# Six accumulator banks shared out as three and three instead of two and four, in a hybrid decoder layer on eight cores

## The chip, the cores and the metric

The kernel runs on the eight NeuronCores of one Trainium2 chip. Each core computes one sequence of the batch and no core talks to another. The metric is the device time of the slowest core, in microseconds. Before the change its median over three runs is 1093.27 us (1092.79 to 1093.44).

## The reference

One layer over x of 8 x 2048 x 1024, float32. The parts that matter here:

```python
h = rmsnorm(x, pre_mix_norm_w) * (1 + sc_m) + sh_m          # sc, sh, g = silu(c) @ w_ada + b_ada
proj = h @ w_in                                             # 1024 -> 3592 columns
qkv, z, a, b, s_b, s_c, s_h = split(proj)                   # q, k, v, z: 4 heads x 128; s_*: 512 each
qkv = silu(causal_depthwise_conv(qkv, dn_conv_w))           # width 4
g, beta = -exp(a_log) * softplus(a + dt_bias), sigmoid(b)
o = gated_delta_rule(l2norm(q), l2norm(k), v, g, beta)      # S = exp(g)(I - beta k k^T) S + beta k v^T
o_dn = rmsnorm(o, dn_norm_w) * silu(z)
y_sc = s_b * causal_depthwise_conv(s_c * s_h, sc_conv_w)    # width 3
x = x + g_m * rmsnorm(concat(o_dn, y_sc) @ w_out, post_mix_norm_w)
x = x + g_f * rmsnorm(relu(h2 @ w_ff1) ** 2 @ w_ff2, post_ffn_norm_w)
```

## The kernel before, in words

The kernel is written in Bass, with one hand-made instruction stream for each engine and explicit semaphores. Weights are bf16 and matmuls accumulate in PSUM in float32.

**Two phases.** Phase A is the mixer, phase B the MLP. Phase A follows a list `OA`, made on the host by the planner `order_a()`. The list has one entry for each step of each kind of work, in one common order, and each engine's program walks through the same list and issues what is its own. So the order on every engine is fixed by the list, and an instruction that waits holds up all that is behind it on its engine. Phase B follows the list `OB`.

**The projection's units.** Tokens are taken in four groups of 512 (16 tiles of 128). A unit is eight matmuls of 128x512 that fill one PSUM bank (line 790), issued in two halves of four, in two neighbouring ticks of the planner. There are 12 units "q" for each group (q, k and v by 128 columns), 4 units "z", and 12 units "sc" (three parts of four). The output projection has the units "op" (line 802), two for each tile. Small jobs take a bank in the same rotation: the decay logits ("gates", line 773), the sums of squares ("ssq", line 810), the cumulative sums ("gb", lines 816 and 817) and the modulation vectors ("ada", lines 714 and 718). Call this rotation the ring. `RING` numbers its fills; fill n takes `pbanks[n % 2]` and waits, in `fill()`, until the reader of fill n-2 is done. The reader of a q unit is ScalarE: a copy (line 1031) and a scaling by the last tap (line 1035), after which the bank is free. VectorE then adds three taps (line 1250), ScalarE takes the tanh (line 1038) and VectorE the product (line 1257). The readers that free a z unit and the three parts of an sc unit are lines 1267, 1073, 1276 and 1289; that of an op unit is line 1299.

**The delta rule.** Each tile goes through 25 steps (`DN_STEPS`), most of which are four small matmuls into one bank and a read of that bank by ScalarE or VectorE; the next step of the tile needs what was read. Step 4 is "kk" (PE line 858, read by DVE line 1319), step 5 "qk" (863, read by 1322), step 6 "x0" (869, read by ACT 1105, and itself waiting for DVE 1328). Steps 7 to 18 invert a triangular matrix by doubling: "y" (lines 878 and 880, read by DVE 1333 and 1335), "x" (889, read by ACT 1110) and "w" (895, read by ACT 1112). Steps 19 to 21 are "s1" (905, read by DVE 1345), "pr" (912, read by ACT 1115), "o" (918 and 919) and "s3" (923, read by DVE 1355). At most three tiles are under way at once (`NSET`). Two fills keep their bank over several steps: "gr" from step 1 to 3, and "o" from step 21 to 23. The other four banks, `PD`, serve these steps. The class `Banks` gives them out in the planner, first in, first out; a step for which too few banks are empty is not planned in that tick, and the next candidate is tried. On the chip, `bank(m)` waits until the former user of the bank has been read.

**The planner.** Each tick of `order_a` places at most half a unit, and at most two delta-rule steps (three after the last projection unit). Rounds r = 0 to 3 project group r while the tiles of group r-1 go through the delta rule; the last round, r = 4, has only op units and the last tiles ("the drain"). In round 0 no delta-rule step can run.

**Phase B** uses `pbanks[0]` and `[1]` for the first MLP matmul and `[2]` to `[5]` for the second, before and after the change. Two more banks, `ptb`, hold transposes in both phases.

Of the kernel before, what the change touches and what calls it, by code (L numbers as in the profile page):

```python
# [37 lines left out]
DN_STEPS = 25  # L38
GATE_STEP = 23
NSET = 3  # L40
NPD = 4

START = 0.6
CHAIN = 0.75
# [34 lines left out]
class Ticks:  # L79
# [3 lines left out]
    def __init__(self):  # L83
        self.parts = [{}, {}, {}]
        self.now = 0
        self.small = set()
# [49 lines left out]
class Banks:  # L136


    def __init__(self):
        self.empty = [(b, None) for b in range(NPD)]  # L140
        self.held = {}
# [183 lines left out]
RING = {}  # L325
# [3 lines left out]
RING_USER = {n: key for key, n in RING.items()}  # L329
# [29 lines left out]
def build_program():  # L359
# [29 lines left out]
    with st:  # L389
# [29 lines left out]
        pbanks = [st.enter_context(nc.psum_tensor("pb%d" % i, [128, 512], F32)) for i in range(6)]  # L419
        pbanks = [t[:, :] for t in pbanks]  # L420
        ptbs = [st.enter_context(nc.psum_tensor("ptb%d" % i, [128, 1024], BF16)) for i in range(2)]
        ptbs = [t[:, :] for t in ptbs]
        PD = pbanks[2:6]


        ident = AP_.alloc(256)
# [107 lines left out]
        def sem(name):  # L534
            return st.enter_context(nc.semaphore(name))
# [10 lines left out]
        ada_dve = sem("ada_dve")  # L546
# [59 lines left out]
        ada_after = np.cumsum([ADA_INC[j // 2] for j in range(12)]).tolist()  # L606
# [5 lines left out]
            return RING_DONE[(kind, idx, part)]  # L612

        def ring_bank(kind, idx, part):
            return pbanks[RING[(kind, idx, part)] % 2]

        def pre_of(kind, idx):
            return PRE[PRE_USE[(kind, idx)] % NPRE]
# [20 lines left out]
        def set_bank(t, m):  # L639
            return PD[PD_USE[(t, m)][0]]  # L640

# [43 lines left out]
        def pe_program(pe):  # L685
            def fill(kind, idx, part):
                n = RING[(kind, idx, part)]
                if n - 2 < 4:
                    pe.wait_ge(ada_dve, ada_after[n - 2])
                    return pbanks[n % 2]  # L690
                was, j, at = RING_USER[n - 2]
                if was == "q":
                    pe.wait_ge(tap_act, j + 1)
                elif was == "z":
                    pe.wait_ge(zg_dve, j + 1)
                elif was == "sc":
                    pe.wait_ge((sc_act, sc_ch, sc_dve)[at], j + 1)
                elif was == "op":
                    pe.wait_ge(yo_dve, 2 * j + at + 1)
                elif was == "ada":  # L700
                    pe.wait_ge(ada_dve, ada_after[j])
                else:
                    pe.wait_ge(sm_act, SM_AT[(was, j)])
                return pbanks[n % 2]

            def ada(j, ps):
                stg = wst[j] if j < 4 else wst2[j % 2]
# [45 lines left out]
            for kind, idx, part, step in OA:  # L753
                if kind == "ht" and step == 0:
# [5 lines left out]
                    for a in range(2):  # L760
                        for kc in range(8):
                            at = (kc % 4) * 256 + a * 128
                            i = pe.transpose(ptbs[kc // 4][:, at:at + 128], XN[a][:, kc * 128:(kc + 1) * 128], ident)
                    i.then_inc(ht_pe, 1)
                elif kind == "gates":
                    pe.wait_ge(hT_act, 8 * (idx + 1))
                    pe.wait_ge(hT_dve, 8 * (idx + 1))
                    if idx == 0:
                        pe.wait_ge(gate_in, 16)
                    ps = fill(kind, idx, part)  # L770
                    for t in range(GT):
                        for kc in range(8):
                            i = pe.matmul(ps[:, t * 8:t * 8 + 8], lhsT=hTs[idx][:, kc, t * 128:(t + 1) * 128], rhs=wgate_s[:, kc, :], start=(kc == 0), stop=(kc == 7))
                    i.then_inc(ring_pe, 1)
                elif kind in ("q", "z", "sc") and step < 2:
# [6 lines left out]
                    if step == 0:  # L782
                        if g == 0 and c == 0:
                            pe.wait_ge(win_in[sl], 16)
                        ps = fill(kind, idx, part)
                    ps = ring_bank(kind, idx, part)
                    for kc in range(4 * step, 4 * step + 4):
                        lhsT = hTs[g][:, kc, c * 128:(c + 1) * 128] if kind == "z" else win_s[sl][:, kc, c * 128:(c + 1) * 128]
# [4 lines left out]
                elif kind == "op" and step < 2:  # L793
                    if step == 0:
                        if idx == 0:
                            pe.wait_ge(wout_rdy, 2)
                        pe.wait_ge(*act_mark(idx, "oc"))
                        pe.wait_ge(sc_dve, 4 * (idx // GT + 1))
                        fill(kind, idx, part)
                    ps = ring_bank(kind, idx, part)  # L800
                    for kc in range(4 * step, 4 * step + 4):
                        i = pe.matmul(ps, lhsT=ocatT[:, kc, idx * 128:(idx + 1) * 128], rhs=wout_s[:, kc, part * 512:(part + 1) * 512], start=(kc == 0), stop=(kc == 7))  # L802
# [131 lines left out]
            for kind, i0, i1, i2 in OB:  # L934
                if kind == "lnb" and i2 == 7:
                    lnb(i0)
                elif kind == "ff1":
                    b, p = i0, i1
                    n, g = b * 4 + p, b // 4
# [37 lines left out]
        def act_program(act):  # L977
# [21 lines left out]
            for kind, idx, part, step in OA:  # L999
# [20 lines left out]
                elif kind == "gates":  # L1020
                    act.wait_ge(ring_pe, ring_done(kind, idx, part))
                    if idx >= 1:
                        act.wait_ge(gb_pool, GBP * (idx - 1) + 9)
                    act.copy(out=gx, in_=ring_bank(kind, idx, part)[:, 0:32]).then_inc(sm_act, 1)
                elif kind == "q":
                    c = idx % 12
# [657 lines left out]
```

## Time and profile before

| | |
|---|---|
| median of three runs | 1093.27 us (1092.79 to 1093.44) |
| the profiled execution, its own time | 1094.21 us |
| its span, slowest core (core 4) | 1092.1 us |
| spans of the eight cores | 1081.1 to 1092.1 us |
| PE / DVE / ACT / POOL busy, share of the span | 82% / 52% / 44% / 19% |
| round 0 (units of q alone) | about 58 to 112 us |
| rounds 1, 2 and 3 | about 112 to 526 us |
| the drain | about 526 to 616 us |
| phase B | about 616 to 1092 us |

PE is TensorE, DVE VectorE, ACT ScalarE, POOL GpSimd. An engine's idle time is named after the instruction that ended it: "PE pb L790 <- ACT arena L1035" is time in which PE stood before a matmul of line 790 until the ScalarE instruction of line 1035 was done. PEclk is the granted TensorE clock as a share of 2.4 GHz, so 0.50 is 1.2 GHz throughout a stretch.

### The profile page before, as it was taken

The page shows a single profiled execution, that of the slowest core. Times are in us where ns is not written, and L with a number is a line of the kernel's source. Part 1 is how long each engine was busy: PE and PEld are TensorE (multiplying, and loading weights), DVE is VectorE, ACT ScalarE, POOL GpSimd, SP SyncE. Part 2 cuts the span into 40 slices and gives each one's busy share as a digit, 9 for nine tenths or more (in the row PEclk, how much of TensorE's full clock was granted, in tenths as well). Part 3 has the DMA queues.
Part 4 walks back from the last instruction along what each step waited for, and adds up shares of the span by engine and source line. Part 5 has one row for each costly group of instructions (what it writes and reads, how often), then busy time and mean ns, then how long its engine had stood idle before and what let it go on. Part 6 is the DMA issues. An engine that isn't in the chain of part 4 may idle for free.

```text
span 1092.1 us, 21853 instructions; the slowest of 8 cores (1081.1 to 1092.1 us)
## 1 busy us (share of the span) xinstructions
PE 890.9 (82%) x7024; PEld 555.6 (51%) x7024; DVE 568.5 (52%) x1030; ACT 476.7 (44%) x1115; POOL 210.3 (19%) x481
## 2 busy tenths in 40 slices
PE   0166687786787887779878899999999999999996
PEld 0132354443443544445544566666665666666663
DVE  1057578674785776776674333535353534333323
ACT  1266466744766554555556323233323232232311
POOL 5022333421223122242321100101000000000000
PEclk9998789997898998999979999999999999999998
DMA  9999447336001002221960870202020201001000
GB/s 172 181 184 149 59 87 126 49 79 90 28 21 39 2 2 40 40 40 14 156 104 2 145 126 1 78 1 78 2 77 2 79 1 59 20 34 45 1 40 38
DMA packets 45324, 67.90 MB, mean 62 GB/s; under 512 B 4000, under 2 KB 33824, under 8 KB 45216
## 3 DMA queue, kind: packets, MB, share of 16 engines
q0 software_dynamic: 35424, 38.82, 25.2%
q1 hardware_dynamic: 9792, 27.70, 7.6%
q8 instruction: 61, 1.00, 0.4%
q14 instruction: 47, 0.39, 0.1%
HBM read 96.93 MB, written 8.39 MB: 96 GB/s over the span
## 4 chain that ended last, share of the span: by engine, by line
PE 62%; issue 11%; DVE 9%; ACT 9%; DMA 5%; POOL 3%; DVEq 1%; ACTq 0%; POOLq 0%
PE pb L954 21%; PE pb L973 15%; PE pb L790 12%; PE pb L802 4%; DMA arena<-w_ada 3%; DVE arena L1250 2%; DMA arena<-w_out 2%; ACT arena L991 1%; ACT arena L988 1%; ACT arena L1035 1%; DVE arena L1355 1%; POOL arena L1426 1%; PE pb L839 1%; ACT arena L1018 1%; PE ptb L744 1%
## 5 line engine op out<-in xcount | busy, mean ns | idle before, releaser
L790 PE MATMUL pb<-arena 128*128 128x512 bf16 x896 | 247.1, 408 | 38.8 <-ACT arena L1035 24.2
L954 PE MATMUL pb<-arena 128*128 128x256 bf16 x2048 | 228.6, 273 | 1.8 <-DVE arena L1299 1.8
L973 PE MATMUL pb<-arena 128*128 128x512 bf16 x1024 | 228.4, 379 | 0.0
L954 PEld LDWEIGHTS pb<-arena 128*128 128x128 bf16 x2048 | 200.3, 98 | 31.8 <-issue 2.2
L1137 ACT ACTIVATE arena<-pb 128x512 f32<-128x512 f32 x128 | 76.4, 597 | 258.1 <-PE pb L954 240.0
L1379 DVE TENSOR_TENSOR arena<-arena 128x512 bf16<-128x512 f32 x128 | 87.6, 691 | 175.6 <-ACT arena L1137 175.6
L973 PEld LDWEIGHTS pb<-arena 128*128 128x128 bf16 x1024 | 99.6, 98 | 110.9
L790 PEld LDWEIGHTS pb<-arena 128*128 128x128 bf16 x896 | 80.7, 102 | 116.3 <-issue 64.7
L1250 DVE SCALAR_TENSOR_TENSOR arena<-arena 128x512 f32<-128x512 f32 x144 | 108.8, 764 | 33.0 <-ACT arena L1035 24.6
L1424 POOL TENSOR_SCALAR arena<-arena 128x1 f32<-128x1 f32 x64 | 14.6, 229 | 483.4 <-DVE arena L1387 193.2
L802 PE MATMUL pb<-arena 128*128 128x512 bf16 x256 | 71.6, 414 | 9.1 <-DVE arena L1295 6.3
L1534 POOL COPY arena<-arena 128x128 bf16<-128x128 bf16 x80 | 31.9, 403 | 114.1 <-PE pb L895 113.8
L1257 DVE SCALAR_TENSOR_TENSOR arena<-arena 128x512 bf16<-128x512 f32 x48 | 33.4, 696 | 19.5 <-ACT arena L1038 18.6
L1213 DVE SCALAR_TENSOR_TENSOR arena<-arena 128x512 f32<-128x512 bf16 x32 | 24.0, 749 | 36.2 <-PE ptb L744 25.3
L1335 DVE TENSOR_TENSOR arena<-pb,arena 128x256 bf16<-128x256 f32 x80 | 33.0, 416 | 17.9 <-PE pb L880 17.8
L1031 ACT COPY arena<-pb 128x512 f32<-128x512 f32 x48 | 28.0, 583 | 30.4 <-PE pb L790 30.3
L802 PEld LDWEIGHTS pb<-arena 128*128 128x128 bf16 x256 | 23.7, 104 | 33.4 <-issue 18.1
L718 PE MATMUL pb<-arena 128*128 128x1 bf16 x256 | 7.7, 164 | 39.7 <-DMA arena<-w_ada 39.7
L1038 ACT ACTIVATE arena<-arena 128x512 f32<-128x512 f32 x48 | 30.5, 635 | 21.4 <-DVE arena L1250 21.2
L1112 ACT CAST arena<-pb 128x256 bf16<-128x256 f32 x96 | 37.4, 389 | 5.0 <-PE pb L895 5.0
L1146 ACT ACTIVATE arena<-pb 128x512 bf16<-128x512 f32 x32 | 18.8, 593 | 47.2 <-PE pb L973 31.9
L1110 ACT CAST arena<-pb 128x256 bf16<-128x256 f32 x80 | 30.5, 381 | 20.1 <-PE pb L889 15.7
(165 smaller groups left out, 1209.7 us busy)
## 6 DMA issues: line engine op xcount, KB each, us to landing
arena<-x SPq DMA_DIRECT2D x32, 512.0 KB, 4.6
arena<-w_ff POOLq DMA_DIRECT2D x16, 1024.0 KB, 18.2
arena<-w_ada POOLq DMA_DIRECT2D x12, 1024.0 KB, 16.3
out<-arena SPq DMA_DIRECT2D x16, 512.0 KB, 2.6
arena<-w_in POOLq DMA_DIRECT2D x7, 1024.0 KB, 72.7
arena<-w_out POOLq DMA_DIRECT2D x2, 1024.0 KB, 15.4
arena<-b_ada SPq DMA_DIRECT2D x4, 256.0 KB, 8.4
arena<-w_post SPq DMA_DIRECT2D x2, 256.0 KB, 13.0
```

Of the source, the lines that this page charges most:

```text
L790: i = pe.matmul(ps, lhsT=lhsT, rhs=rhs, start=(kc == 0), stop=(kc == 7))
L802: i = pe.matmul(ps, lhsT=ocatT[:, kc, idx * 128:(idx + 1) * 128], rhs=wout_s[:, kc, part * 512:(part + 1) * 512], start=(kc == 0), stop=(k ...
L954: i = pe.matmul(pbanks[n % 2][:, j * 256:(j + 1) * 256], lhsT=w[:, kc, c0:c0 + 128], rhs=yT[:, kc, g * 256:(g + 1) * 256], start=(kc == 0) ...
L973: i = pe.matmul(pbanks[2 + 2 * t + nh], lhsT=hidT[b % 2][:, f, t * 128:(t + 1) * 128], rhs=ff2_s[:, fc, nh * 512:(nh + 1) * 512], start=(f ...
L1038: act.activation(out=pre[:, 0:GTOK], in_=acc, func=AF.Tanh).then_inc(tanh_act, 1)
L1112: act.copy(out=half(B.W, k, 1), in_=half_ps(set_bank(t, "w%d" % k)[:, 0:256], k)).then_inc(inc, 1)
L1137: act.activation(out=RT[n % 2], in_=pbanks[n % 2], func=AF.Relu).then_inc(relu_act, 1)
L1250: dve.scalar_tensor_tensor(out=acc, in0=pre[:, j:j + GTOK], scalar=cwt[:, c, j:j + 1], in1=acc, op0=ALU.mult, op1=ALU.add).then_inc((conv0 ...
L1257: dve.scalar_tensor_tensor(out=qkvT[g % 2][:, c, :], in0=pre[:, 0:GTOK], scalar=1.0, in1=acc, op0=ALU.add, op1=ALU.mult).then_inc(qk_dve, 1)
L1335: dve.tensor_tensor(out=by_head(half(B.Y, k, 0)), in0=by_head(half_ps(set_bank(t, "y%d" % k)[:, 0:256], k)), in1=over_heads(half(masks[:, ...
L1379: dve.tensor_tensor(out=hidT[b % 2][:, 2 * p:2 * p + 2, :], in0=RT[n % 2].rearrange("p (j m) -> p j m", j=2), in1=RT[n % 2].rearrange("p ( ...
L1534: pool.tensor_copy(out=by_head(cols_of[0]), in_=over_heads(cols_of[1])).then_inc(inc, 1)
```

## The change

`NPD` goes from 4 to 3, and `PD` becomes `pbanks[3:6]`. The ring takes `pbanks[n % 3]`, and fill n waits for the reader of fill n-3. No instruction on any engine is added or taken away. The planner runs with three banks for the delta rule, so a step that needed the fourth is placed later in the list.

```diff
-NPD = 4
+NPD = 3
...
-        PD = pbanks[2:6]
+        PD = pbanks[3:6]
...
         def ring_bank(kind, idx, part):
-            return pbanks[RING[(kind, idx, part)] % 2]
+            return pbanks[RING[(kind, idx, part)] % 3]
...
             def fill(kind, idx, part):
                 n = RING[(kind, idx, part)]
-                if n - 2 < 4:
-                    pe.wait_ge(ada_dve, ada_after[n - 2])
-                    return pbanks[n % 2]
-                was, j, at = RING_USER[n - 2]
+                if n - 3 < 4:
+                    pe.wait_ge(ada_dve, ada_after[max(n - 3, 2)])
+                    return pbanks[n % 3]
+                was, j, at = RING_USER[n - 3]
...
-                return pbanks[n % 2]
+                return pbanks[n % 3]
```

## Rows read from the trace of the kernel before

**Rows 1.** Busy time by stage; PEclk, DMA share and GB/s last.
```profile
58.00:112.00 54.00, 32.48 (x192) 14.42 (x192) 37.18 (x59) 32.82 (x62) 17.60 (x36) 0.86 1.11 161
112.00:257.00 145.00, 110.52 (x1112) 68.08 (x1113) 99.79 (x185) 86.10 (x221) 45.85 (x103) 0.90 0.49 80
257.00:390.00 133.00, 104.32 (x886) 58.61 (x884) 92.16 (x170) 80.89 (x210) 32.22 (x83) 0.90 0.11 28
390.00:526.00 136.00, 111.83 (x896) 61.41 (x896) 97.37 (x172) 72.53 (x187) 40.43 (x89) 0.95 0.23 35
526.00:616.00 90.00, 70.95 (x596) 40.32 (x596) 53.66 (x110) 49.66 (x152) 24.75 (x44) 0.91 0.56 84
```

**Rows 2.** Waits of PE, 55 to 616 us: total, times, longest.
```profile
PE pb L790 <- ACT arena L1035: 24.2, 15, 3.1
PE pb L869 <- DVE arena L1328: 20.4, 12, 2.9
PE pb L810 <- ACT arena L1035: 11.0, 6, 3.3
...
PE pb L790 <- DVE arena L1267: 6.3, 3, 2.7
...
PE pb L714 <- ACT arena L1035: 0.3, 1, 0.3
```

**Rows 3.** Waits of PE in round 0, 58 to 112 us.
```profile
PE pb L790 <- ACT arena L1035: 12.4, 5, 3.1
...
PE pb L810 <- ACT arena L1035: 1.7, 2, 1.2
```

**Rows 4.** Timeline of round 0: start, us, engine, idle time before in brackets.
```profile
82.54 4.44 PE L790 MATMUL pb<-arena 128*128 128x512 bf16 x12 [2.56 <-ACT arena L1035]
...
86.11 0.59 ACT L1031 COPY arena<-pb 128x512 f32<-128x512 f32 x1 [2.58 <-PE pb L790]
...
87.52 1.60 DVE L1250 SCALAR_TENSOR_TENSOR arena<-arena 128x512 f32<-128x512 f32 x2 [1.53 <-ACT arena L1035]
...
98.43 5.13 PE L790 MATMUL pb<-arena 128*128 128x512 bf16 x12 [3.07 <-ACT arena L1035]
...
102.20 0.59 ACT L1031 COPY arena<-pb 128x512 f32<-128x512 f32 x1 [2.79 <-PE pb L790]
...
103.61 0.75 DVE L1250 SCALAR_TENSOR_TENSOR arena<-arena 128x512 f32<-128x512 f32 x1 [1.74 <-ACT arena L1035]
```

**Rows 5.** A short stretch of round 0 by busy time; the clock is third from last.
```profile
98.40:103.20 4.80, 4.77 (x12) 1.73 (x13) 3.47 (x6) 1.63 (x3) 0.56 (x3) 0.50 1.14 155
```

**Rows 6.** Timeline, rounds 1 to 3: first and last ring wait answered by a waiting reader.
```profile
134.48 1.86 PE L790 MATMUL pb<-arena 128*128 128x512 bf16 x4 [2.71 <-DVE arena L1267]
...
140.40 0.58 ACT L1031 COPY arena<-pb 128x512 f32<-128x512 f32 x1 [0.64 <-PE pb L790]
...
472.05 1.87 PE L790 MATMUL pb<-arena 128*128 128x512 bf16 x4 [2.77 <-ACT arena L1035]
...
476.00 0.69 DVE L1289 TENSOR_TENSOR arena<-pb,arena 128x512 bf16<-128x512 f32 x1 [1.70 <-PE pb L790]
```

**Rows 7.** Timeline: first late delta-rule fill and the read it would need.
```profile
131.16 0.55 PE L863 MATMUL pb<-arena 128*128 128x128 bf16 x7
...
131.66 0.68 DVE L1319 TENSOR_TENSOR arena<-pb,arena 128x512 bf16<-128x512 f32 x1
```

**Rows 8.** Timeline: the largest one, at 278.44, and what follows it.
```profile
278.44 0.28 PE L895 MATMUL pb<-arena 128*128 128x64 bf16 x4
...
280.71 0.38 ACT L1112 CAST arena<-pb 128x256 bf16<-128x256 f32 x1
...
282.86 0.34 PE L810 MATMUL pb<-arena 128*128 128x1 bf16 x8 [1.96 <-ACT arena L1035]
```

**Rows 9.** Timeline: the last one, in the drain.
```profile
579.60 0.39 PE L905 MATMUL pb<-arena 128*128 128x128 bf16 x4
580.10 0.38 ACT L1112 CAST arena<-pb 128x256 bf16<-128x256 f32 x1
```

## The prediction

> **What bounds the kernel now.** I read the page's busy times first, then busy time by stage, then the waits of TensorE (PE), and last the timeline around single waits. Phase B (616 to 1092 us) has the same banks and order afterwards, so all must happen between 58 and 616 us. There PE is busy for 60% of round 0 (32.48 of 54 us), 76 to 82% of rounds 1 to 3 and 79% of the drain, DVE for 60 to 72% and ACT for 53 to 61% [rows 1]. No engine is full: the fixed order and its waits set the time, with PE nearest to its limit except in round 0, where DVE is busier than PE.
>
> PE's waits between 55 and 616 us come in two kinds. Those of the ring are waits for a reader of the fill two before: before line 790 for lines 1035 (24.2 us) and 1267 (6.3), before line 810 for line 1035 (11.0), and thirteen smaller ones down to 0.3 us before line 714. These sixteen rows of the view sum to 59.0 us [rows 2]. Of these 14.1 us lie in round 0 [rows 3], 44.5 in rounds 1 to 3, 0.4 in the drain. The other kind are waits for a tile's own chain, such as line 869 for 1328 (20.4 us) [rows 2]; no bank cures them.
>
> A wait of PE costs time only if someone then waits for PE. In round 0 this shows twice: PE stands 2.56 us for line 1035, then ACT stands 2.58 us for PE, and DVE 1.53 us for ACT; again 3.07, 2.79 and 1.74 us [rows 4]. That is the ping-pong of two banks.
>
> **Part 1, the ring gets a third bank.** For each ring fill I compared the end of the read of the fill three before with the time at which PE was ready. Of 173 fills none would have waited; so the whole 59 us of PE's standing is removed at first order. What that is worth I take from the reader of the unit that had waited: the smaller of PE's wait and of that reader's own idle time before it, where PE ended that. In round 0 this gives 2.5 and 2.8 us in the two places of [rows 4] and 0.6 at one ssq, together 5.8 us. DVE regains less, 1.53 + 1.74 = 3.3 us, and DVE has 37 us of work in the stage. I take 4 us of gain, bounds 3.3 and 5.8. In rounds 1 to 3, 24 ring waits are answered in this way, from 0.64 us (a q unit that had waited at 134.48) to 1.70 us (at 472.05) [rows 6]; the smaller values sum to 16.3 us, 37% of the 44.5. Bounds: nothing, if the lead of PE is lost at the next wait for a chain, and 44.5, if all of it is kept. I take 16.3, the value that is nearest to rows. The drain has nothing to gain: 0.4.
>
> **Part 2, the delta rule loses a bank.** Before, none of the 396 reused fills of `PD` waited for a bank; the smallest margin was 0.1 us. I replayed the given order of fills over three banks. The bank is then mostly that of the fill three before, and in 147 of about 400 cases of the fill two before, because "gr" and "o" hold one over several steps. With the times of this trace, 61 of 395 fills start before their bank would have been read. The first is the "qk" of tile 1 at 131.4 us, whose bank line 1319 is still reading until 132.3: 1.0 us late [rows 7]. The largest is the "w" of tile 5 at 278.4, for a read by line 1112 that ends at 281.1: 2.7 us [rows 8]. The last is at 579.6, for a read that ends at 580.5: 0.9 us [rows 9]. Together 35.9 us: none in round 0, 29.1 in rounds 1 to 3, 6.7 in the drain. Behind a late fill stand, on PE, the next half unit of the projection and the other tiles' steps, and for these ACT and DVE wait.
>
> What is passed on? Below: nothing, where PE would have stood a little later anyway. So at 278: PE stands 2.7 us there, but its wait of 1.96 us at 282.86 goes [rows 8], and 0.8 is left. Above: all 35.9, and more if PE arrives earlier than now at these fills. I use the share measured for the ring, 37%: 13.1 us of loss.
>
> **Part 3, the list.** In the list of before, the fourth bank is needed at just two steps, the "x" and "w" of step 14 of tile 3 and of tile 7, each while another tile holds "gr" and a third holds "o". The planner will put them off by one or two ticks. Rounds 2 and 3 start q units only when tiles 3 and 7 have passed step 21, so a slip can show there; a tick is about 1.8 us (225 ticks in the 414 us of rounds 1 to 3). The ends of rounds 1 and 2 have five and two ticks without a unit to take it up. Bounds 0 and 4 us; I take 1. The start (fill 4 waits for the third modulation vector's read) costs nothing: `gates` waits for VectorE work queued behind all four vectors. DMA: no DMA issue moves past another; the w_ada loads wait for ring units and shift with them, and DMA is below half busy in rounds 1 to 3 [rows 1]. In round 0 it is full, but the view of PE's waits has none for a DMA after 55 us.
>
> **Sum.** -4 - 16.3 + 13.1 + 1 = -6.2 us. The profiled execution took 1094.21 us (span 1092.1 and 2.1 around it), which gives 1088.0; the median of the runs is 0.9 us lower, so 1087.1 us for a median. What this kernel's measurement can tell from no change is about 0.2%, 2.2 us.
>
> **The clock.** PE's granted clock in rounds 0 to 3 is 0.86, 0.90, 0.90 and 0.95 [rows 1], that is, part of the time at 1.2 instead of 2.4 GHz. With 28, 20, 20 and 10% of the stages at the lower level this is 84 us. After the standing of 3.07 us the next twelve matmuls ran at 1.2 GHz, 0.427 us each [rows 4, 5]. My sum leaves the clock as it is, since waits are removed at one place and added at another. The Trainium skill, "TensorE: Matmul & The Clock Gate", section "A second HAM failure mode: psum-queue depth-cycling", says that a kernel which cycles through PSUM banks with small idles between groups makes the clock go back and forth and loses throughput. The trace agrees as far as it shows both levels; by that rule the sum would be lower if standing falls in all, and would stay if the delta rule's new waits make up for it.
>
> **The rivals.**
>
> *Slower: the delta rule's three banks bind.* Its fills are short (0.28 us for four matmuls of "w") and their readers stand in queues of ACT and DVE behind reads of 0.6 to 0.7 us. If 80% of the lateness is passed on, Part 2 costs 28.7 instead of 13.1 us: 1087.1 + 15.6 = 1102.7 us. With the other terms kept it decides from a share of 54%: 19.3 of 35.9 us. For it: 12 of the late fills stand in the drain, where three tiles step in every tick and there is nothing to gain, and a PE that no longer waits at the ring reaches these fills sooner. Against it: 52 of the 61 are late by at most 1.0 us, and the chain waits of 20.4 us can swallow some. The Trainium skill, "Perfetto Trace Analysis", section "Optimizing Tensor Performance", says that independent matmul groups should rotate through different banks so that the read of one overlaps the next group's matmuls; read for the delta rule it speaks for this rival, read for the ring against it.
>
> *No change: the wait only changes its place.* ACT and DVE serve both rotations in one queue each. Where they lag, PE stands at the next thing it needs, whichever bank is free, as at 278 us. Then rounds 1 to 3 come out even, round 0 gives 4, the drain takes about 2.5 and the list 1: -0.5 us, 1092.8 us.
>
> *More: the clock comes back too.* 84 us at the lower level do the work of 42. If the ring's shorter standing gives back a quarter of that, 10.5 us more are gained: 1076.6 us. Against it: the lateness of Part 2 brings standing back.
>
> **How the numbers follow.** Forecast 0.42 (a gain of 2.2 to 12 us), slower 0.28, no change 0.20, more 0.10. The predicted time is that of the forecast, 1087.1 us; its own range is 1081 to 1091. The range for 8 in 10 reaches to both outer rivals, 1077 to 1102 us. Faster by over 0.2%: 0.42 + 0.10 = 0.52; within: 0.20; slower: 0.28.
>
> **What would show each step.** Part 1 is right if the rows of PE before lines 790 and 810 for line 1035 (35.2 us now) fall under 5 us, and if in round 0 ACT's line 1031 no longer waits 2.6 to 2.8 us for PE, with line 816 of the first group (114.9 us now) reached about 4 us earlier. Part 2 is right if PE gets new waits before lines 895, 863, 858 and 905 for lines 1112, 1110, 1322 and 1355 of 15 to 40 us in all, and if the drain, 90 us now, gets 2 to 3 us longer. Part 3 is right if rounds 2 and 3 begin with the same distance to the steps of tiles 3 and 7. It is wrong in sign if PE's waits between 58 and 616 us don't fall, or if rounds 1 to 3 (414 us now) get longer.

## The result and the profile after

| | before | after |
|---|---|---|
| median | 1093.36 us (1092.79 to 1095.13, 4 runs) | 1084.49 us (1081.27 to 1085.87, 4 runs) |
| ratio | | 0.9912 (0.9886 to 0.9938) |
| the profiled execution, its own time | 1094.21 us | 1083.5 us |
| its span, slowest core | 1092.1 us (core 4) | 1082.0 us (core 5) |

The kernel became 8.9 us faster by the medians, 9.6 us by the ratio. In a second comparison, on the chip of e1 to e3, the ratio was 0.9925 (0.991 to 0.9939), 8.2 us. The brackets behind ratios are 95% intervals. The ratios leave out executions in which the cores of a die ran at a lower granted clock, and microseconds below are such a ratio times the median of before, about 1092 us.

Waits of PE between 55 and 610 us in the kernel after: total, times, longest.

```profile
PE pb L869 <- DVE arena L1328: 23.1, 12, 3.6
...
PE pb L802 <- DVE arena L1295: 8.0, 1, 8.0
PE pb L895 <- ACT arena L1110: 7.7, 11, 2.3
PE pb L895 <- DVE arena L1322: 7.2, 5, 2.4
...
PE pb L895 <- ACT arena L1112: 5.3, 4, 2.3
PE pb L863 <- DVE arena L1355: 4.7, 5, 2.1
...
PE pb L790 <- ACT arena L1035: 2.7, 3, 1.1
...
PE pb L810 <- ACT arena L1035: 0.7, 2, 0.4
```

Against [rows 2], PE's waits before lines 790 and 810 for line 1035 fell from 35.2 to 3.4 us. New waits for readers of the delta rule's banks came up, most of them before lines 895 and 863. With the smaller rows before lines 858, 869, 880, 889, 905 and 918 they come to 38.5 us.

**Where the time went.** The next table gives the length of each stage in us, from the first matmul of line 773 of one round to that of the next (round 0 ends at the first matmul of line 816; the drain runs from the last matmul of line 790 to the last of line 802). Each boundary is the median of its times on the eight cores, and a length is the difference between two such boundaries. It is from one profiled execution of each kernel, so differences under about 1 us should not be read. The kernels of the experiments are in it too.

| kernel | round 0 | round 1 | round 2 | round 3 | drain | phase B |
|---|---|---|---|---|---|---|
| before | 55.3 | 138.6 | 130.7 | 137.0 | 89.1 | 477.6 |
| after | 50.7 | 134.6 | 132.5 | 132.8 | 89.7 | 477.7 |
| after, second time | 50.7 | 134.9 | 132.2 | 132.3 | 90.4 | 477.7 |
| e1: ring 2, delta rule 3 | 55.5 | 143.3 | 132.9 | 137.4 | 89.5 | 477.7 |
| e2: the list alone | 54.6 | 138.1 | 131.8 | 136.7 | 88.5 | 477.7 |
| e3: round 0 alone | 50.7 | 138.4 | 130.7 | 136.2 | 88.7 | 477.7 |
| e4: bank given back in the drain | 50.7 | 135.2 | 132.6 | 132.6 | 87.0 | 477.7 |
| e5: ring 4, delta rule 2 | 50.7 | 153.5 | 140.3 | 140.4 | 103.1 | 477.7 |
| e6: 6, then 3/3, then 2/4 | 50.5 | 136.3 | 132.3 | 132.1 | 87.1 | 477.7 |
| e7: after, w_out sooner | 50.6 | 135.9 | 128.3 | 132.6 | 91.8 | 477.6 |
| e8: e4 and e7 together | 50.7 | 134.3 | 127.8 | 133.0 | 87.2 | 477.7 |
| e9: before, w_out sooner | 55.0 | 143.3 | 124.6 | 136.7 | 87.2 | 477.7 |
| e10: before, standing filled | 51.8 | 138.7 | 129.1 | 136.7 | 87.7 | 477.7 |
| e11: e1, standing filled | 51.3 | 140.9 | 133.2 | 136.4 | 89.7 | 477.7 |

So the gain lies in rounds 0, 1 and 3 (4.6, 4.0 and 4.2 us), while round 2 got 1.8 us longer (1.5 in the second execution) and the drain 0.6 (1.3).

The busy times of the slowest core by stage, rounds 0 to 3 and the drain, PEclk third from last (here round 0 ends at the next line 773). First the kernel before (core 4):

```profile
58.90:115.80 56.90, 33.35 (x197) 15.29 (x198) 37.18 (x59) 36.08 (x67) 18.54 (x40) 0.83 1.10 161
115.80:254.90 139.10, 107.55 (x1074) 65.86 (x1075) 98.34 (x180) 81.05 (x208) 44.91 (x99) 0.92 0.47 77
254.90:388.60 133.70, 105.46 (x891) 59.06 (x889) 92.32 (x172) 81.94 (x217) 32.22 (x83) 0.89 0.12 30
388.60:524.40 135.80, 111.28 (x921) 61.65 (x919) 97.84 (x173) 71.81 (x187) 40.42 (x89) 0.95 0.22 33
524.40:614.40 90.00, 72.46 (x608) 40.95 (x608) 53.79 (x110) 50.12 (x153) 24.75 (x45) 0.91 0.56 84
```

Then the kernel after (core 5):

```profile
60.40:112.00 51.60, 32.28 (x196) 15.20 (x197) 36.53 (x59) 35.72 (x67) 23.23 (x40) 0.81 1.12 164
112.00:246.20 134.20, 102.88 (x1071) 63.93 (x1072) 98.46 (x180) 81.28 (x205) 45.18 (x98) 0.96 0.52 84
246.20:379.00 132.80, 100.72 (x895) 57.63 (x892) 92.62 (x174) 83.53 (x219) 32.42 (x84) 0.94 0.14 31
379.00:513.50 134.50, 113.06 (x922) 61.86 (x920) 97.72 (x173) 73.11 (x187) 41.28 (x89) 0.94 0.24 36
513.50:604.20 90.70, 70.73 (x608) 39.62 (x604) 53.75 (x110) 50.01 (x152) 24.07 (x44) 0.96 0.54 81
```

On these two cores the same matmuls keep PE busy for 102.88 instead of 107.55 us in round 1, for 100.72 instead of 105.46 in round 2 and for 70.73 instead of 72.46 in the drain, where the granted clock rose from 0.92, 0.89 and 0.91 to 0.96, 0.94 and 0.96. PE's time without a matmul, stage length less busy time, fell by 4.2 us in round 0 (56.9 - 33.35 = 23.55, now 19.32), stayed in round 1 (31.6, now 31.3) and rose by 3.8 us in round 2 (28.2, now 32.1). Rounds 0 and 3 had no higher clock (0.83 to 0.81, 0.95 to 0.94).

These two fences compare different cores, so here are the medians of all eight, from the first matmul of line 773 to the last of line 802. "Standing" is the time without a matmul.

| kernel | PE busy | PE standing | clock, rounds 0 to 3 and drain |
|---|---|---|---|
| before | 426.1 | 124.9 | 0.84, 0.92, 0.91, 0.94, 0.92 |
| after | 418.3 | 122.3 | 0.84, 0.94, 0.92, 0.95, 0.96 |
| after, second time | 419.6 | 121.6 | 0.83, 0.94, 0.92, 0.95, 0.96 |
| e1: ring 2, delta rule 3 | 423.8 | 133.5 | 0.83, 0.91, 0.95, 0.96, 0.98 |
| e2: the list alone | 425.0 | 124.5 | 0.84, 0.93, 0.90, 0.94, 0.96 |

PE's standing fell by only 2.6 to 3.4 us in all, though its waits for readers of the ring fell by 54 us (57.9 to 4.2, medians of the cores): other waits took their place. Its busy time, for the same matmuls, fell by 6.5 to 7.8 us: most of the gain on PE's own timeline is faster matmuls, while the prediction's sum counted standing alone. Over all cores the clock rose in round 1 and in the drain, and hardly in round 2. The rise in round 1 goes with the ring's third bank: e1, without that bank, does not have it (0.91). The rise in the drain does not: e1 and e2 have it too, with two banks for the ring, and e2 has the old banks throughout.

A few rows of the timeline of round 0 after, which answer to [rows 4]:

```profile
92.41 4.44 PE L790 MATMUL pb<-arena 128*128 128x512 bf16 x12
...
96.62 0.56 ACT L1031 COPY arena<-pb 128x512 f32<-128x512 f32 x1
...
97.92 1.02 PE L790 MATMUL pb<-arena 128*128 128x512 bf16 x4 [1.07 <-ACT arena L1035]
...
102.56 0.59 ACT L1031 COPY arena<-pb 128x512 f32<-128x512 f32 x1
```

Twelve matmuls take 4.44 us here too, part of them at 1.2 GHz, but they start without a wait: the third bank is filled while ACT still works. In round 0 ACT's line 1031 stands for PE once, for 3.2 us at the first unit, instead of three times, 8.2 us. The ping-pong is gone, the slow units are not.

### The profile page after: what moved, and what is told of

Read it like the earlier page. It is cut to its first block, busy times and chain, and to the rows that moved or that the text cites. A ratio compares the mean times of both kernels' runs of the same rounds, so it can differ in the third digit from the quotient of the medians.

```text
span 1082.0 us, 21854 instructions; the slowest of 8 cores (1074.3 to 1082.0 us)
## 1 busy us (share of the span) xinstructions
PE 880.5 (81%) x7024; PEld 551.0 (51%) x7024; DVE 568.1 (53%) x1030; ACT 479.8 (44%) x1115; POOL 215.7 (20%) x481
## 4 chain that ended last, share of the span: by engine, by line
PE 61%; issue 12%; ACT 9%; DVE 9%; DMA 5%; POOL 3%; DVEq 1%; ACTq 0%; POOLq 0%
PE pb L954 21%; PE pb L973 16%; PE pb L790 11%; PE pb L802 4%; DMA arena<-w_ada 4%; DVE arena L1250 2%; DMA arena<-w_out 2%; ACT arena L991 2%; ACT arena L988 1%; PE pb L895 1%; POOL arena L1426 1%; PE pb L839 1%; DVE arena L1355 1%; PE ptb L744 1%; ACT arena L1018 1%
## 5 line engine op out<-in xcount | busy, mean ns | idle before, releaser
L790 PE MATMUL pb<-arena 128*128 128x512 bf16 x896 | 242.4, 404 | 2.7 <-ACT arena L1035 2.7
L973 PE MATMUL pb<-arena 128*128 128x512 bf16 x1024 | 228.4, 379 | 0.0
L790 PEld LDWEIGHTS pb<-arena 128*128 128x128 bf16 x896 | 81.2, 102 | 75.2 <-issue 22.1
L802 PE MATMUL pb<-arena 128*128 128x512 bf16 x256 | 68.1, 401 | 8.5 <-DVE arena L1295 8.0
L895 PE MATMUL pb<-arena 128*128 128x64 bf16 x384 | 27.0, 193 | 25.0 <-ACT arena L1110 7.7
L1112 ACT CAST arena<-pb 128x256 bf16<-128x256 f32 x96 | 36.8, 384 | 9.1 <-PE pb L895 9.0
L1457 POOL COPY arena<-arena 128x3 f32<-128x3 f32 x48 | 17.4, 363 | 112.6 <-ACT arena L1031 111.5
L802 PEld LDWEIGHTS pb<-arena 128*128 128x128 bf16 x256 | 23.5, 102 | 31.3 <-issue 13.8
```

Of the source, the lines that this page charges most:

```text
L790: i = pe.matmul(ps, lhsT=lhsT, rhs=rhs, start=(kc == 0), stop=(kc == 7))
L895: i = pe.matmul(half_ps(ps[:, h * 64:(h + 1) * 64], k), lhsT=B.Y[:, hs], rhs=half(B.W[:, hs], k, 1))
L973: i = pe.matmul(pbanks[2 + 2 * t + nh], lhsT=hidT[b % 2][:, f, t * 128:(t + 1) * 128], rhs=ff2_s[:, fc, nh * 512:(nh + 1) * 512], start=(f ...
L1112: act.copy(out=half(B.W, k, 1), in_=half_ps(set_bank(t, "w%d" % k)[:, 0:256], k)).then_inc(inc, 1)
```

## The experiments

The edits of e1 to e6 are shown in short form; the kernels that ran write the same with a table of banks by stage. Each ratio is against the kernel before on the same chip: e1 to e3 on one chip, e4 to e7 on a second, e8 and e9 on a third, e10 and e11 on a fourth.

### e1: only the loss

```diff
-NPD = 4
+NPD = 3                      # list and delta rule as after the change
-        PD = pbanks[2:6]
+        PD = pbanks[3:6]     # ring stays n % 2, bank 2 idle
```

> Only the loss: the delta rule gets three banks and the list planned for three, the ring keeps two, and one bank lies idle. By the prediction's terms (13.1 us of passed-on lateness and 1 us for the list) the time goes from 1093.4 to about 1107 us, with new waits of PE before lines 895, 863, 858 and 905. The rival 'the wait only changes its place' expects the lateness to be swallowed by PE waits that were there anyway: within 2 us of before, 1092 to 1095 us. The rival 'three banks bind' expects 1115 us or more.

Measured: 1.0086 (1.0064 to 1.0108), 9.4 us slower. Waits of PE, 55 to 640 us:

```profile
PE pb L790 <- ACT arena L1035: 20.8, 12, 3.1
...
PE pb L895 <- ACT arena L1110: 8.7, 11, 2.3
PE pb L810 <- ACT arena L1035: 7.9, 8, 3.3
...
PE pb L895 <- ACT arena L1112: 4.5, 4, 2.3
PE pb L895 <- DVE arena L1322: 4.5, 3, 2.4
...
PE pb L863 <- DVE arena L1355: 4.0, 5, 2.1
```

The new waits are there. Counted as for the kernel after they come to 30.7 us, and the ring's waits for line 1035 fell from 35.2 to 28.7 us at the same time: a part of what the delta rule's banks cost is taken from the ring's standing. That is the rival's mechanism at work in part, but not to the point where nothing is left. The loss is 9.4 us of the 35.9 us of lateness, 26%, where the prediction had 37%. It lies mostly in round 1 (138.6 to 143.3 us). The second comparison of the kernel after was on the same chip (0.9925). The difference is what the ring's third bank is worth once the delta rule has three: 1.61%, 17.6 us (give or take 3). From e1 to the kernel after PE's standing falls by 11.2 to 11.9 us and its busy time by 4.2 to 5.5 (medians of the cores).

### e2: only the list

```diff
-        if len(fills) > len(self.empty):
+        if len(fills) > len(self.empty) - 1:     # planned for three, given out from four
```

> Only the list: steps are placed as if the delta rule had three banks, but on the chip it has four and the ring two, as before. The prediction's third term was 1 us of loss (bounds 0 and 4): 1094.4 us. A rival reading is that the changed order itself brings part of the gain: then this run is 1 to 4 us below before, and stands out in round 1, where 13 ticks differ.

Measured: 0.9998 (0.9988 to 1.0009). The list changes as foreseen: the two steps 14 come two ticks later, the order of steps differs over 15 ticks in round 1's end and three in round 2's, and tiles 3 and 7 still pass step 21 in the same tick. It is worth nothing that these runs can tell.

### e3: the third bank in round 0 alone

```diff
+    # ring: n % 3 until the first delta-rule step, n % 2 from then on
+    # delta rule: banks 2 to 5; its first use of bank 2 waits for the ring's last reader there
```

> The ring has three banks only until the first tile of the delta rule starts; from then on two and four, with the list of before. The prediction gave round 0 4 us (3.3 to 5.8): 1089.4 us, with all of it between 59 and 115 us. The rival is that a lead won in round 0 is given back at the next fixed chain (the w_out load behind the last modulation vector, or the start of a round): then 1092 to 1093.5 us.

Measured: 0.9973 (0.996 to 0.9986), 2.9 us faster. Round 0 takes 50.7 us as in the kernel after, 4.6 us less than before; by the timed runs 1.5 to 4.4 us of it reach the end.

### The kernel after once more

> The changed kernel once more, on the same chip as the three others, for the differences between them: 1084.5 us. Every theory expects the same.

Measured: 0.9925 (0.991 to 0.9939), 8.2 us faster.

### e4: the bank given back in the drain

```diff
+        if r == NGR:
+            banks.empty += [(2, None)]           # ring: n % 2 from here on
```

> The changed kernel, but from the start of the drain the ring uses two banks and the delta rule four. The drain grew by 0.6 us on the median core where the prediction had 2.5 us of loss. If that 0.6 is the banks' price, this run is 0 to 1 us below the changed kernel (0.991 to 0.993 of before) and its drain is back to 89.1 us. The rival is that the drain's late fills cost what was predicted and something else hid it: then the drain falls by 2 us or more.

Measured: 0.9901 (0.9886 to 0.9915). The drain takes 87.0 us, 2.7 us less than in the kernel after (3.4 less than in its second execution), where the prediction had 2.5 us of loss for the drain. By the ratios the run is 2.6 us below the second comparison of the kernel after, with intervals that overlap a little. The rival of this expectation holds: the price was there, and something else hid it. The busy time of the drain in this kernel (core 4):

```profile
513.00:600.10 87.10, 70.42 (x608) 39.17 (x604) 53.66 (x110) 49.65 (x152) 24.68 (x44) 0.94 0.57 85
```

Before the change the drain ran at 0.91 with PE busy for 72.46 us, here at 0.94 with 70.42 us busy, with the same banks in the drain and the same order of its steps. It is not e4's alone: e2, e9 and e10, whose drains have the old banks and the old order too, took 88.5, 87.2 and 87.7 us against 89.1 before. So up to 2 us between the drains of before and after are not the banks. They go with the clock (0.92 before and 0.96 in e2, medians of the cores); what raised it there no run shows.

### e5: four banks for the ring, two for the delta rule

```diff
-NPD = 4
+NPD = 2                                          # PD = pbanks[4:6], ring n % 4
```

> One step further the same way: four banks for the ring, two for the delta rule, the list planned for two. If the ring's wait is spent with the third bank (its waits for line 1035 fell from 35.2 to 3.4 us), the fourth bank brings nothing, and the delta rule's loss of 9.4 us for its first bank is followed by a larger one: 20 to 60 us slower than the changed kernel, 1.01 to 1.05 of before. The rival, that the banks are symmetric and each for the ring is worth what it costs, expects 0.98 to 1.00 of before.

Measured: 1.0371 (1.0353 to 1.039), 48.7 us slower than the kernel after (0.9925). Round 0 stays at 50.7 us. Of the waits of PE, 55 to 650 us:

```profile
PE pb L869 <- DVE arena L1328: 31.3, 13, 4.0
...
PE pb L880 <- DVE arena L1355: 11.7, 11, 2.0
...
PE pb L895 <- ACT arena L1101: 7.1, 9, 1.3
```

The second of these rows is now a "y" of one tile waiting until the state update of another has been read. Of the three splits tried, three and three is the best, and the loss on this side (48.7 us) is five to six times that on the other (8.2 to 9.6 us).

### e6: banks by stage

```diff
+    # ring: n % 6 in round 0, n % 3 in rounds 1 to 3, n % 2 in the drain
```

> Banks by stage: six for the ring in round 0, where the delta rule doesn't run, three and three in rounds 1 to 3, two and four in the drain. If DVE and the depth of the buffers in memory limit round 0 once the third bank is there, its length stays at 50.7 us and the run equals the one with the drain's bank given back (0.991 to 0.993 of before). If banks still limit round 0, it becomes shorter than 50.7 us by 1 us or more.

Measured: 0.9902 (0.9889 to 0.9915), the same as e4, with a round 0 of 50.5 us. Three banks are enough there.

### e7: w_out loaded sooner

```diff
-            if ada and n % 7 == 4:
+            if ada and n % 6 == 4:               # on the kernel after the change
```

> The changed kernel with the eight modulation jobs every 6 ticks instead of every 7, so that the load of w_out, which is issued behind the last of them, starts some 7 ticks sooner. In the changed kernel PE stands 8.0 us before the first op unit (6.3 before the change), at a fixed 23 us behind the last modulation job. If this chain is why round 2 got no shorter (132.5 us, 130.7 before), the wait before line 802 goes, and the run is 4 to 8 us below the changed kernel: 0.984 to 0.988 of before. If round 2 is bound by the delta rule's banks, the time stays within 1.5 us of the changed kernel.

Measured: 0.9896 (0.9881 to 0.991), 3.2 us below the second comparison of the kernel after, less than expected, and the two intervals touch. The wait before the first op unit fell from 8.0 to 1.4 us:

```profile
PE pb L912 <- DVE arena L1345: 2.0, 1, 2.0
PE pb L802 <- DVE arena L1295: 1.4, 1, 1.4
```

Round 2 fell by 4.2 us to 128.3 us. In the table the drain is 91.8 instead of 89.7 us, but the drain's length taken core by core has the medians 90.6 and 90.2 us, so no loss there is shown.

### e8: the two follow-ups together

The edits of e4 and e7.

> The changed kernel with both follow-ups: two and four banks in the drain, and the modulation jobs every 6 ticks. Apart they are 0.9901 and 0.9896 of before, where the changed kernel is 0.9912 to 0.9925. If they act at different places (the drain gets 2.7 to 3 us shorter, round 2 gets 4 us shorter) they add up: 0.986 to 0.988 of before, 1076 to 1078 us. If round 2's gain is given back by the drain's clock, as it seems with the sooner w_out alone (drain 91.8 instead of 89.7 us), the run equals the better of the two, 0.989 to 0.990.

Measured: 0.9832 (0.9794 to 0.987), median 1075.4 us, the fastest kernel here: 18 us faster than before (14 to 22). The drain is 87.2 us and round 2 127.8 us, so the two act at different places. Two gains that add up were to give 0.986 to 0.988; the measured ratio is lower than that, with an interval that reaches into it.

### e9: w_out sooner with the old split

```diff
-            if ada and n % 7 == 4:
+            if ada and n % 6 == 4:               # on the kernel before the change
```

> The kernel before (two and four banks) with the modulation jobs every 6 ticks: what the sooner w_out is worth without the third bank. PE stood 6.3 us before the first op unit. If the fixed chain behind w_out swallowed the third bank's gain in round 2, then with the chain out of the way round 2 is longer with two banks (more than 128.3 us, the changed kernel's with the same list) by 1 us or more: here 128.5 to 131 us. If the third bank is worth nothing in round 2 in any case, round 2 is 126 to 128 us here and the run is 2 to 5 us below before.

Measured: 0.9961 (0.9941 to 0.9981), and round 2 took 124.6 us, shorter than with three and three (128.3 us). So the idea that the w_out chain swallowed the third bank's gain in round 2 falls: in round 2 the exchange of a bank brings nothing, with the chain or without it. But round 1 took 143.3 us here, 4.7 us more than in the kernel before and 7.4 more than with three and three (e7). More modulation jobs in a given time means more fills in the ring. PE's waits for readers of the ring in round 1 are 22.1 us here, 16.4 before and 2.6 in e7 (medians of the cores), which fits a ring of two banks that can't take them in time. Rounds 1 and 2 together are 269.3 us before, 267.9 here, 267.1 after and 264.2 in e7.

### e10: two banks, with the standing filled

26 matmuls of 128x512 whose result nobody reads, in front of five q units of round 0, on the kernel before.

```diff
+FILLER = {("q", 4, 0): 6, ("q", 5, 0): 5, ("q", 6, 0): 5, ("q", 8, 0): 3, ("q", 10, 0): 7}
             def fill(kind, idx, part):
                 n = RING[(kind, idx, part)]
+                for _ in range(FILLER.get((kind, idx, part), 0)):
+                    pe.matmul(pbanks[2], lhsT=ident, rhs=win_s[0][:, 0, :], start=True, stop=True)
```

> The kernel before, with 26 matmuls of 128x512 that compute nothing that is used, issued into an idle bank in round 0 in front of five units of q that stand 1.5 to 3.1 us for the ring (3 to 7 each, shorter than the wait at either clock). The banks and waits are those of before. If the third bank's gain in round 0 is the order of work alone, round 0 stays at about 55 us here and the run at 1.000 of before. If a part of it is TensorE's clock, which falls to 1.2 GHz behind the standing, the units run at 2.4 GHz, ACT's wait of 2.6 to 2.8 us for PE shrinks to 1 us, and round 0 gets 1 to 3 us shorter: 0.997 to 0.999 of before.

Measured: 0.9962 (0.9946 to 0.9978), 4.1 us faster with more work on PE and the old banks. Round 0 by busy time (core 3), to be read against the first row of each of the two fences above:

```profile
58.50:111.20 52.70, 34.68 (x224) 16.32 (x225) 36.87 (x59) 36.23 (x67) 20.42 (x40) 0.95 1.11 159
```

And rows of PE and ACT in the same round (timeline), which answer to [rows 4]:

```profile
81.82 2.75 PE L790 MATMUL pb<-arena 128*128 128x512 bf16 x12 [1.87 <-ACT arena L1035]
...
98.26 0.59 ACT L1031 COPY arena<-pb 128x512 f32<-128x512 f32 x1 [1.10 <-PE pb L790]
...
102.50 0.59 ACT L1031 COPY arena<-pb 128x512 f32<-128x512 f32 x1
```

The clock of round 0 is 0.95 instead of 0.83. The twelve matmuls behind the wait at 81.82 take 2.75 us (4.44 at the same place before), those behind the next such wait too, at 96.18 (5.13 before), ACT's wait of 2.8 us for PE is 1.1 us, and the round takes 51.8 us, 3.5 us less, where the third bank saves 4.6. In the timed runs the fillers brought no less than the third bank in round 0 alone (4.1 against 2.9 us, intervals that overlap). So most of what two banks cost in round 0 was not their number as such, but units that ran at 1.2 GHz behind PE's standing.

### e11: the same in all rounds, on e1

65 such matmuls in front of 17 ring fills that stood over 1 us, on the kernel of e1.

```diff
+FILLER = {("q", 4, 0): 5, ("q", 5, 0): 2, ("q", 6, 0): 6, ("q", 8, 0): 3, ("q", 10, 0): 7, ("q", 14, 0): 3,
+          ("q", 18, 0): 3, ("sc", 0, 2): 2, ("z", 2, 0): 4, ("ssq", 9, 0): 7, ("sc", 4, 1): 2, ("ssq", 11, 0): 3,
+          ("op", 2, 0): 2, ("z", 6, 0): 3, ("q", 36, 0): 2, ("q", 45, 0): 5, ("sc", 10, 2): 6}
```

> Two banks for the ring, three for the delta rule and one idle bank, as in the run with that split, with 65 unused matmuls in front of 17 ring fills that stand over 1 us, in all rounds. That run took 1.0086 of before; the third bank for the ring then brought 1.6%, 17.6 us. If the part of this that is clock is 4 us, as the slope between cores suggests (0.14 us for each matmul of 512 columns at the lower level, 28 fewer of them), this run is 2 to 4 us below it: 1.005 to 1.007 of before. If the clock has no part, it stays at 1.0086 or rises a little, up to 1.011.

Measured: 1.0023 (1.0006 to 1.004) where e1 had 1.0086: 6.9 us less (give or take 3), more than expected. The two ratios are from two chips, each against the kernel before on its own. Rounds 0 and 1 of e1 (core 4):

```profile
59.30:115.40 56.10, 34.48 (x196) 15.02 (x197) 37.05 (x59) 36.10 (x67) 19.31 (x40) 0.82 1.10 166
115.40:258.60 143.20, 109.16 (x1071) 65.33 (x1072) 99.02 (x180) 81.33 (x206) 43.89 (x98) 0.91 0.46 74
```

And of e11 (core 7):

```profile
58.40:110.50 52.10, 34.18 (x220) 16.05 (x221) 36.96 (x59) 36.19 (x67) 19.84 (x40) 0.96 1.12 166
110.50:252.70 142.20, 110.76 (x1081) 66.53 (x1082) 98.96 (x180) 81.46 (x205) 43.71 (x98) 0.92 0.49 78
```

With 24 matmuls more, round 0 of e11 has about the same busy time on PE as that of e1 (34.18 against 34.48 us here, 34.2 against 33.9 by the medians of the cores). By the medians of the table 4.2 of the 6.9 us are in round 0 and 2.4 in round 1. So against the 17.6 us that the ring's third bank brings over e1, 6.9 us can be had without a bank, by keeping PE at work while it waits. Whether the other 10.7 us need the bank, or only fillers at places that were not tried, is open.

## Why the prediction was right, and where it missed

**The direction and the size: right.** 1087.1 us was forecast (1077 to 1102), 1084.5 was measured; -6.2 us against -8.9 us. That the sum came so near is in part luck. Its terms -4, -16.3, +13.1 and +1 stand against -2.9, -14.7, +9.4 and 0 by the runs, and the misses partly cancel. And it was to be a fall of PE's standing at an unchanged clock; the standing fell by 2.6 to 3.4 us, and the clock, which the sum put at nothing, made up for the rest.

**Part 1, the ring: the waits went as foretold.** The waits for line 1035 fell to 3.4 us, under the 5 us that were to show it, and the first line 816 came 3.8 us earlier by the cores' medians. Of PE's 59.0 us of ring waits all but some 4 us went. For round 0 the prediction took 4 us; the round got 4.6 us shorter, and alone it is worth 2.9 us at the end (1.5 to 4.4). For rounds 1 to 3 it took 16.3 us; 17.6 us less round 0's 2.9 leave 14.7, measured over e1, whose ring stood less than that of before. A part of this is the clock of round 1 (0.91 in e1, 0.94 after), which was no part of the term.

**Part 2, the delta rule's bank: right in kind, sized too high.** The new waits are 38.5 us, inside the 15 to 40 that were to show them. The replay's 35.9 us of lateness were read off the old trace, with a ring of two; e1, which has that ring, shows 30.7 us of such waits. The step that failed in size is the share passed on: 37%, borrowed from the ring, against a measured 9.4 us (7.0 to 11.8), 26%. In the drain the 2.5 us were right (2.7 to 3.4 us by e4), though the drain itself grew by only 0.6 to 1.3.

**Part 3, the list: the order of steps as foreseen, its price not.** 1 us was taken, nothing was measured (at most 1.3 us either way).

**The clock: the step that failed.** "My sum leaves the clock as it is, since waits are removed at one place and added at another." PE's standing did move rather than go, but the clock rose all the same in round 1 and in the drain, and PE's busy time fell by 6.5 to 7.8 us. A count in the traces points the same way: in phase A the next matmul began 0.35 to 0.48 us behind 140 of the 128x512 matmuls in the kernel before (median of the cores), behind 112 after (114.5 in the second execution) and behind 123.5 in e1. Between the cores of one execution each one more goes with about 0.14 us more before and after, which would make 28 fewer worth some 4 us. But the slope is 0.03 us in the second execution of the kernel after, so this is a hint and no measurement. What e10 and e11 show by experiment is that filling PE's standing with unused matmuls, the banks unchanged, is worth 4.1 and 6.9 us. The rule of the Trainium skill that was weighed in the prediction ("TensorE: Matmul & The Clock Gate", section "A second HAM failure mode: psum-queue depth-cycling") is that small idles between groups, as a kernel cycles through PSUM banks, make the clock swing and cost throughput. The trace agrees for round 0: with the idles filled its clock is 0.95 instead of 0.83. The rival "more" had this mechanism, with 10.5 us on top of the forecast; the measured whole is between the two. In round 0, though, the clock did not come back with the third bank (0.83 before, 0.81 after), as the rival had it. There the bank gave slow units time to finish: twelve matmuls still take 4.44 us, and nobody stands for them.

**The slower rival** was wrong at three banks and right at two: 1.0371 in e5. **The rival of no change** holds for round 2, which got 1.8 us longer, and in part for e1, where the ring's waits gave up 6.5 us. The prediction didn't split rounds 1 to 3, and why round 2 gains nothing from the exchange is still open. The w_out chain is not the reason (e9).

**What is open:** how the 9 us divide between clock and order as causes. PE's busy time takes the larger part, but a slow matmul can also fill a time in which PE would have stood, so the terms don't simply add. What raised the clock in the drain is open too. In the ring's gain, 6.9 of 17.6 us could be had with these fillers; others were not tried.

## What to carry to other kernels

When a rotation of accumulator banks makes the matmul engine stand for a few microseconds at a time, count two costs: the standing that a reader then waits for, and the matmuls behind it that run at half the clock (twelve in 5.13 instead of 2.75 us here). Lining up each fill with the read of the bank that it would get under another split, on the trace of before, foretold the new waits fairly well (35.9 us against 30.7 in e1 and 38.5 in the kernel after); only about a quarter of such lateness reached the end. Give banks by stage: here three and three while both rotations run, and two and four in the drain, and a fixed load chain moved ahead, together gave about twice the gain of the change.

## What the runs showed of the hardware that was not expected

26 matmuls of 128x512 (5.5 us of work at 0.21 us each) whose results are thrown away made the kernel 4.1 us faster, because the granted clock of the 53 us around them went from 0.83 to 0.95. The same eight-core program has cores whose spans differ by 11 us (1081.1 to 1092.1 us) with the same work. The cores with more matmuls at 1.2 GHz tend to be the slower ones: over the stages from 115 us to the end of the drain the correlation is about 0.5 before and 0.6 after, but only 0.25 in the second execution of the kernel after.
